# A macaron block on eight cores: the second tile's load in two halves, and another order of work on the last tile

## What was changed

At the start, tile B is split into two halves of 256 tokens, B1 and B2. B1 is loaded right behind A; the first slab is issued after the third piece of A instead of the third piece of B; B2 is loaded once the second of four parts of the second slab has landed, and the third slab once the last part has. The squares of A and of B1 are summed over the chunks by eight matmuls with ones, not by VectorE. Eight matmuls whose result is not used follow A's norm. The first two slabs run in the order A, B1, A, B1, B2, B2. ScalarE runs nothing between a Ln and its Exp in the schedule. The gains are loaded by ScalarE's queue.

At the end, the last square of E goes straight into a second matmul with ones; D's final products get a later priority than E's chain; three of E's eight final products run on GpSimd, with the gain put on x earlier by ScalarE; E's chunks are stored one by one, in turn by SyncE's and ScalarE's queues. A GpSimd product on a small tile runs near the start. The input is laid out in blocks that fit the halves. The rest of the block is as before.

```diff
-XPIECES = (("l", "r"), ("a",), ("a",), ("l",), ("r",))
+XPIECES = (("l", "r"), ("l", "r"), ("a",), ("l",), ("r",))
 
 HPIECES = (("a",), ("l", "r"), ("a",), ("l",), ("r",))
 WO_ORDER = (0, 1, 2, 4, 5, 6, 3, 7)
+
+
+XBLOCKS = (512, 256, 256, 512, 264, 256)
+
+STORE_ORDER = (0, 4, 1, 2, 5, 3, 7, 6)
+
+TAIL_SHARED = (4, 5, 6)
...
+        locked = False
...
+                    if locked and e == "act" and op.name != "exp":
+                        continue
...
+            if op.name == "ln":
+                locked = True
+            elif op.name == "exp":
+                locked = False
...
+    def part(self, name, lo, w, piece):
+
+        t = TileD(self.i)
+        t.name, t.W, t.tok0 = name, w, self.tok0 + lo
+        t.col, t.xcol = self.col + lo, self.xcol + lo
+        t.xpieces = t.pieces = (piece,)
+        t.sq = []
+        return t
...
-        def norm_accum(t, c):
+        def norm_accum(t, c, short=False):
+
             W = t.W
+            if short and c == DC - 1:
+                i = nxt("sq", NSQ)
+                S.add("act", lambda e, i=i, t=t, c=c: e.activation(out=sq[:, i, 0:t.W], in_=x_ap(t, c), func=AF.Square),
+                      reads=x_reg(t, c), writes=[("sq", i)], name="sq", cost=ns_act(W))
+                t.parts = [(sqf[:, t.sqf, 0:W], ("sqf", t.sqf)), (sq[:, i, 0:W], ("sq", i))]
+                return
             i = nxt("sq", NSQ)
             S.add("act", lambda e, i=i, t=t, c=c: e.activation(out=sq[:, i, 0:t.W], in_=x_ap(t, c), func=AF.Square),
                   reads=x_reg(t, c), writes=[("sq", i)], name="sq", cost=ns_act(W))
@@ -449,21 +489,28 @@
             else:
                 a, b = acc_ap(t), sq[:, i, 0:W]
                 rd = acc_reg(t) + [("sq", i)]
-            if c == DC - 1:
+            if c == DC - (2 if short else 1):
                 k = t.sqf = nxt("sqf", 2)
                 o, wr = sqf[:, k, 0:W], [("sqf", k)]
+                t.parts = [(o, ("sqf", k))]
             else:
                 o, wr = acc_ap(t), acc_reg(t)
             S.add("dve", lambda e, a=a, b=b, o=o: e.tensor_tensor(out=o, in0=a, in1=b, op=ALU.add),
                   reads=rd, writes=wr, name="sqadd", cost=160.0 + W / 1.92)
 
-        def norm_finish(t, gi, final=False, late=0.0, step=0.0):
+        def norm_finish(t, gi, final=False, late=0.0, step=0.0, shared=()):
+
             W = t.W
             bank = float_bank()
-            k = t.sqf
-            S.add("pe", lambda pe, bank=bank, k=k, W=W: pe.matmul(banks[bank][:, 0:W], lhsT=ones[:, :],
-                                                                rhs=sqf[:, k, 0:W], start=True, stop=True),
-                  reads=[("sqf", k), ("ones",)], writes=[("ps", bank)], name="ss", cost=ns_pe(W), floating=True)
+            n = len(t.parts)
+            for k, (r, reg) in enumerate(t.parts):
+                S.add("pe", lambda pe, bank=bank, r=r, k=k, n=n, W=W: pe.matmul(banks[bank][:, 0:W], lhsT=ones[:, :],
+                                                                              rhs=r, start=(k == 0), stop=(k == n - 1)),
+                      reads=[reg, ("ones",)], writes=[("ps", bank)], name="ss", cost=ns_pe(W), floating=True)
+            norm_apply(t, bank, gi, final, late, step, shared)
+
+        def norm_apply(t, bank, gi, final, late, step, shared=()):
+            W = t.W
             S.add("act", lambda e, t=t, bank=bank, W=W: e.activation(out=rstd_ap(t), in_=banks[bank][:, 0:W], func=AF.Ln,
                                                                      bias=epsb[:, 0:1], scale=1.0),
                   reads=[("ps", bank), ("eps",)], writes=rstd_reg(t), name="ln", cost=ns_act(W), table="ln")
@@ -471,22 +518,29 @@
                   reads=rstd_reg(t), writes=rstd_reg(t), name="exp", cost=ns_act(W), table="ln")
             for c in range(DC):
                 o = x_ap(t, c) if final else h_ap(t, c)
+                if c in shared:
+                    S.add("pool", lambda e, t=t, o=o: e.tensor_tensor(out=o, in0=o, in1=rstd_ap(t), op=ALU.mult),
+                          reads=x_reg(t, c) + rstd_reg(t), writes=x_reg(t, c), name="fin", cost=ns_pool(W))
+                    continue
                 S.add("dve", lambda e, t=t, c=c, gi=gi, o=o: e.scalar_tensor_tensor(
                     out=o, in0=x_ap(t, c), scalar=gains[:, gi, c:c + 1], in1=rstd_ap(t),
                     op0=ALU.mult, op1=ALU.mult),
                     reads=x_reg(t, c) + rstd_reg(t) + [("c_gains",)], writes=x_reg(t, c) if final else h_reg(t, c),
                     name="fin" if final else "napply", cost=ns_stt(W), late=late + step * c)
-                if final and c % 2 == 1:
-                    store_chunks(t, c // 2)
+                if final and not shared and c % 2 == 1:
+                    store_chunks(t, c - 1, 2)
+            if shared:
+                for k, c in enumerate(STORE_ORDER):
+                    store_chunks(t, c, 1, "act" if k % 2 else "sp")
             t.sq = []
 
-        def store_chunks(t, q):
-            o0 = t.tok0 * DC + 2 * q * t.W
-            S.add("sp", lambda e, t=t, q=q, o0=o0: e.dma_start(
-                out=outT[:, o0:o0 + 2 * t.W].rearrange("p (c w) -> p c w", c=2),
-                in_=xs[t.xslot][:, 2 * q:2 * q + 2, t.xcol:t.xcol + t.W]),
-                reads=x_reg(t, 2 * q) + x_reg(t, 2 * q + 1), writes=[("out", t.name, q)],
-                dma_key=("st", t.xslot, t.xcol, q), name="store", nbytes=128 * 8 * t.W)
+        def store_chunks(t, c, n, eng="sp"):
+            o0 = t.tok0 * DC + c * t.W
+            S.add(eng, lambda e, t=t, c=c, n=n, o0=o0: e.dma_start(
+                out=outT[:, o0:o0 + n * t.W].rearrange("p (c w) -> p c w", c=n),
+                in_=xs[t.xslot][:, c:c + n, t.xcol:t.xcol + t.W]),
+                reads=[r for k in range(n) for r in x_reg(t, c + k)], writes=[("out", t.name, c)],
+                dma_key=("st", t.xslot, c) if t.is_first else ("st", eng), name="store", nbytes=128 * 4 * n * t.W)
...
-        def gateup(k, tiles, skew, wide=(), hooks={}):
-
-            work = [(s, tiles[0]) for s in range(skew)]
+        def gateup(k, tiles, skew, wide=(), hooks={}, begin=0):
+
+            work = [(s, tiles[0]) for s in range(begin, skew)]
             for t in tiles[1:]:
-                work += [(s, t) for s in range(skew)]
+                work += [(s, t) for s in range(begin, skew)]
...
-        def down(k, tiles, after):
+        def down(k, tiles, after, tail=None):
+
             for half in range(2):
                 for t in tiles:
                     W = t.W
                     for d in range(4 * half, 4 * half + 4):
                         slot = get_slab(("dn", k, d))
                         bank = next_bank()
+                        reg = [r for fc in range(FC) for r in hid_reg(t, fc)] + ring_reg(slot)
                         mm_group(bank, W, [(ring[:, slot, fc * 128: fc * 128 + 128], hid_ap(t, fc)) for fc in range(FC)],
-                                 [r for fc in range(FC) for r in hid_reg(t, fc)] + ring_reg(slot), name="down")
+                                 reg, name="down", fine_reads=([reg] * FC if t is tail and half else None))
                         S.add("dve", lambda e, t=t, d=d, bank=bank, W=W: e.scalar_tensor_tensor(
                             out=x_ap(t, d), in0=banks[bank][:, 0:W], scalar=0.5, in1=x_ap(t, d),
                             op0=ALU.mult, op1=ALU.add),
                             reads=[("ps", bank)] + x_reg(t, d), writes=x_reg(t, d), name="xupd", cost=ns_stt(W))
-                        norm_accum(t, d)
+                        norm_accum(t, d, short=t is tail)
+                        if t is tail and d in TAIL_SHARED:
+                            S.add("act", lambda e, t=t, d=d: e.mul(out=x_ap(t, d), in_=x_ap(t, d), mul=gains[:, G_FINAL, d:d + 1]),
+                                  reads=x_reg(t, d) + [("c_gains",)], writes=x_reg(t, d), name="xg", cost=ns_act(W))
...
+        S.add("pool", lambda e: e.memset(t16p[:, :], 0.0), writes=[("t16p",)], name="warm", cost=100)
+        S.add("pool", lambda e: e.tensor_tensor(out=t16p[:, :], in0=t16p[:, :], in1=t16p[:, :], op=ALU.mult),
+              reads=[("t16p",)], writes=[("t16p",)], name="warm", cost=300)
...
+        def norm_by_pe(t, bank, late):
+
+            W = t.W
+            for c in range(DC):
+                i = nxt("sq", NSQ)
+                S.add("act", lambda e, i=i, c=c: e.activation(out=sq[:, i, 0:W], in_=x_ap(t, c), func=AF.Square),
+                      reads=x_reg(t, c), writes=[("sq", i)], name="sq", cost=ns_act(W))
+                S.add("pe", lambda pe, i=i, c=c: pe.matmul(banks[bank][:, 0:W], lhsT=ones[:, :], rhs=sq[:, i, 0:W],
+                                                         start=(c == 0), stop=(c == DC - 1)),
+                      reads=[("sq", i), ("ones",)], writes=[("ps", bank)], name="ss", cost=ns_pe(W), floating=True)
+            norm_apply(t, bank, G_FFN1, False, late, 0.0)
+            return i
+
```

(64 more changed lines are left out.)

## The program it belongs to

```python
D_MODEL = 1024; BATCH = 4; SEQ = 4096; D_CONV = D_POOL = 512; D_FF = 2816
CONV_WIDTH = 3; POOL_WINDOWS = (2, 4, 8, 16)

def swiglu(h, w_gate, w_up, w_down):
    return (jax.nn.silu(h @ w_gate) * (h @ w_up)) @ w_down

def reference(...):
    x = x + 0.5 * swiglu(rms_norm(x, norm_ffn1), ffn1_w_gate, ffn1_w_up, ffn1_w_down)
    h = rms_norm(x, norm_mix)
    v, gate_b, gate_c, u = split(h @ w_in)               # 4 x 512 columns
    y_a = gate_b * causal_depthwise_conv(gate_c * v, conv_w)
    pooled = trailing_mean(u, POOL_WINDOWS) - u           # 4 groups of 128 channels
    y_b = einsum("bsgc,gcd->bsgd", pooled, pool_w) * pool_scale
    x = x + concat([y_a, y_b]) @ w_out
    x = x + 0.5 * swiglu(rms_norm(x, norm_ffn2), ffn2_w_gate, ffn2_w_up, ffn2_w_down)
    return rms_norm(x, norm_final)
```

## Baseline

| what | before |
|---|---|
| time, median of 3 runs | 1137.92 us (1137.71 to 1138.27) |
| the profiled execution's own time | 1138.38 us |
| its span on the slowest core (core 1) | 1136.8 us |
| spans of all cores | 1132.8 to 1136.8 us |
| TensorE matmul busy | 1097.4 us, 97% of the span, 6280 instructions |
| VectorE, ScalarE, GpSimd busy | 416.4, 311.0, 50.5 us |
| chain that ended last | TensorE 95%, DMA 2%, VectorE 1% |

### Profiler output for the unedited kernel

The page is one execution under the profiler, slowest core; times in us unless marked ns, Lnnn a source line. Parts: engine busy times, 40 slices in busy tenths (PEclk is TensorE's granted clock), DMA queues, the critical chain, the costliest instruction groups (busy, mean ns, idle before and its releaser), DMA issues.

```text
span 1136.8 us, 17229 instructions; the slowest of 8 cores (1132.8 to 1136.8 us)
## 1 busy us (share of the span) xinstructions
PE 1097.4 (97%) x6280; PEld 613.7 (54%) x6280; DVE 416.4 (37%) x808; ACT 311.0 (27%) x626; POOL 50.5 (4%) x99
## 2 busy tenths in 40 slices
PE   1999999999999999999999999999999999999995
PEld 0444444444444444444446766676676576666654
DVE  4311121247774212132435222222877722222225
ACT  4211111125534114111236212112455421111112
POOL 1000000000000000000000000000000000000000
PEclk9999999999999999999999999999999999999998
DMA  8974332633562635326492762215709626322024
GB/s 185 171 127 80 55 58 41 112 65 60 99 108 54 112 74 125 54 49 103 86 204 105 114 124 52 52 28 90 122 1 144 117 40 111 71 54 54 12 52 150
DMA packets 23171, 99.93 MB, mean 88 GB/s; under 512 B 2736, under 2 KB 6960, under 8 KB 16944
## 3 DMA queue, kind: packets, MB, share of 16 engines
q0 software_dynamic: 13680, 81.93, 41.9%
q1 hardware_dynamic: 9408, 16.90, 4.6%
HBM read 172.32 MB, written 8.42 MB: 159 GB/s over the span
## 4 chain that ended last, share of the span: by engine, by line
PE 95%; DMA 2%; DVE 1%; ACT 0%; issue 0%; SPq 0%; DVEq 0%; ACTq 0%; POOLq 0%
PE ps L426 89%; PE ps L434 6%; DMA xs<-xT 1%; DVE hb L474 1%; DMA ring<-wst 1%; DVE xs L474 0%; SPq L708 0%; PE ps L464 0%; ACT rstd L470 0%; ACT silu L494 0%; ACT rstd L467 0%; DVE hid L497 0%; ACT sq L441 0%; DVE xs L680 0%; DVE acc L457 0%
## 5 line engine op out<-in xcount | busy, mean ns | idle before, releaser
L426 PE MATMUL ps<-hb,ring 128*128 128x512 bf16 (+2 forms) x3800 | 666.6, 337 | 1.4 <-DVE hid L497 1.0
L426 PEld LDWEIGHTS ps<-hb,ring 128*128 128x128 bf16 x3800 | 371.6, 98 | 290.3 <-issue 1.9
L426 PE MATMUL ps<-hid,ring 128*128 128x512 bf16 (+2 forms) x2040 | 357.6, 337 | 1.2 <-DVE xs L680 1.2
L497 DVE TENSOR_TENSOR hid<-silu,ps 128x512 bf16<-128x512 f32 (+2 forms) x220 | 127.6, 583 | 429.1 <-PE ps L426 393.5
L426 PEld LDWEIGHTS ps<-hid,ring 128*128 128x128 bf16 x2040 | 199.5, 98 | 156.8 <-issue 1.5
L494 ACT ACTIVATE silu<-ps 128x512 f32<-128x512 f32 (+2 forms) x220 | 112.6, 515 | 438.9 <-PE ps L426 409.7
L441 ACT ACTIVATE sq<-xs 128x512 bf16<-128x512 f32 (+2 forms) x160 | 84.6, 544 | 290.2 <-DVE xs L552 246.7
L552 DVE SCALAR_TENSOR_TENSOR xs<-ps,xs 128x512 f32<-128x512 f32 (+2 forms) x80 | 46.7, 586 | 166.9 <-PE ps L426 164.8
L407 POOL DMA_DIRECT2D ring<-wst x94 | 49.7, 533 | 1031.0 <-PE ps L426 824.4
L434 PE MATMUL ps<-hb,ring 128*128 128x512 bf16 (+2 forms) x360 | 69.8, 345 | 9.8 <-DMA ring<-wst 9.2
L474 DVE SCALAR_TENSOR_TENSOR hb<-xs,gains_sb,rstd 128x512 bf16<-128x512 f32 (+2 forms) x120 | 68.3, 641 | 10.3 <-ACT rstd L470 10.1
(11 more groups left out here) (34 smaller groups left out, 167.0 us busy)
## 6 DMA issues: line engine op xcount, KB each, us to landing
ring<-wst POOLq DMA_DIRECT2D x48, 1024.0 KB, 12.4
ring<-wst POOLq DMA_DIRECT2D x32, 704.0 KB, 6.4
xs<-xT SPq DMA_DIRECT2D x12, 512.0 KB, 10.0
ring<-wst POOLq DMA_DIRECT2D x8, 768.0 KB, 9.7
outT<-xs SPq DMA_DIRECT2D x12, 512.0 KB, 8.9
xs<-xT SPq DMA_DIRECT2D x4, 264.0 KB, 5.0
outT<-xs SPq DMA_DIRECT2D x4, 264.0 KB, 2.2
ring<-wst POOLq DMA_DIRECT2D x4, 256.0 KB, 7.8
```

Of the source, the lines that this page charges most:

```text
L426: ins = pe.matmul(banks[bank][:, 0:W], lhsT=l, rhs=r, start=(i == 0), stop=(i == n - 1))
L497: S.add("dve", lambda e, si=si, bu=bu, W=W, t=t, f=f: e.tensor_tensor(out=hid_ap(t, f), in0=silu[:, si, 0:W], in1=banks[bu][:, 0:W], op=AL ...
```

## Measured

Run time went down by 0.54%.

The changed kernel takes 1131.38 us (median of 6, 1130.89 to 1136.22) where the kernel before took 1138.23 us: 6.9 us less by the medians, a ratio of 0.9946 with a 95% interval of 0.9936 to 0.9956. It is faster, by 62% of the 11.0 us that were forecast, and 0.4 us above the range.

A forecast was written before the change was run, and what follows sets the result against it. TensorE, busy for 97% of the span, was taken as the bound, so gains lie only before its first and after its last matmul: 7.7 us plus 3.3 us, together 11.0, giving 1127.0 us, range 1122.5 to 1131.0.

The forecast's parts named there:

- the start: Up to TensorE's early matmuls: 7.0 us from an earlier first matmul, 2.7 from faster matmuls, less 2 for waits; net 7.7 us saved.
- the end: After the last matmul: earlier final work on tile E, a direct second sum and fewer VectorE products save 3.3 us together.
- the middle: Between first and last matmul: no saving, since TensorE is busy for 97% of the span.
- the first matmul: At the start: first slab issued earlier, behind A's third piece, so the first real matmul comes at 17.7 us, saving 7.0 us.
- The slow first matmuls: At the start: sums and eight idle matmuls take over the stretch of 16 matmuls at 0.38 us each, saving 2.7 us.
- waits on the second slab and the second half: At the start: second slab and B2 arrive just in time; 2 us taken off, narrower matmuls included.
- narrower matmuls: At the start: their cost is part of the 2 us taken off, together with waits on the second slab and B2.
- Putting the last tile ahead of the next to last: At the end: D's products hold VectorE until 1126.59 us and delay E by 2.1 us, which the change removes.
- The direct second sum: At the end: the direct second sum saves about 0.5 us.
- The products: At the end: five final products instead of eight on VectorE save 1.2 of 3.26 us, if GpSimd keeps up.
- The step that failed: At the end: the claim of 3.3 us saved, with half a microsecond kept back for GpSimd and D's remaining products.

## Afterwards

### Why the prediction was nearly right about the start and wrong about the end

**What was measured, and its cause.** The kernel went from 1138.23 to 1131.38 us, 6.9 us faster, where 11.0 us were forecast: 7.7 at the start, 3.3 at the end, and nothing in between. In the traces of the slowest cores the start gave 6.6 us, the middle 1.3 us, and the end lost 1.0 us. The end had gained 2.8 us by the time the stores had landed, and then lost 4 us, because GpSimd's late products put its drain at the end of the program. A drain is the instruction with which each engine closes the program block: SyncE, which waits for the stores, was done at 1125.9 us, GpSimd's drain at 1129.8, and the block closes when the last engine has drained. With the three products moved to VectorE and nothing else altered, the kernel took 1128.6 us where the changed kernel took 1132.68 and the kernel before 1139.22 on the same chip: 10.6 us faster than before. That this is close to the 11.0 that were forecast for both parts is luck in part, since the middle made good what the start fell short.

**The start: 6.6 us for 7.7, with two terms off.** The prediction put the first matmul at 17.7 us, counting that the first slab of weights would land 6.05 us after its issue as before, or a little later; it landed in 7.99 us, with the transfer of half of the second tile beside it, and the first matmul came at 19.37 where it came at 24.66 before. That term was 5.3 instead of 7.0 us. The slow first matmuls were gone, as forecast: 0.22 us each from 20.72 us on, where the kernel before took 0.38 us for each of its first 16; by these two rates that is worth 2.7 us. The forecast gave this to the sums on TensorE and the idle matmuls ahead of them; which of the two did it was not tried. For waits on the second slab and the second half, and for narrower matmuls, 2 us had been taken off; from the first matmul to the first one over 264 columns, in the second group of tiles, it was 580.42 us before and is 579.15 now, so 1.3 of the 2.7 us were left and, by difference, some 1.4 us had gone on these. The matmul over 264 columns came 6.6 us earlier (605.08 to 598.52).

**The middle: put at nothing, worth 1.3 us.** The prediction held that the change can act only before the first matmul and after the last one, since TensorE is busy for 97% of the span. But the last matmul came 7.8 us earlier (1124.46 to 1116.62), 1.3 us more than the start gave. Before, ScalarE ran a silu between the Ln and the Exp of the last tile's norm, with a table load of 1.28 us ahead of the silu and another ahead of the Exp, and TensorE waited 0.38 and 1.01 us on what came late behind them; now the Exp follows its Ln, and those waits are gone. So the 7.8 us at the last matmul agree with the 7.7 that were forecast for the start by luck. The changed kernel with the old end took 1130.65 us where the kernel before took 1138.62, 8.0 us less: that is the start and the middle together.

**The end: the terms up to the stores were nearly right.** Putting the last tile ahead of the next to last was to save 2.1 us: its update of x began 2.25 us after the last matmul before and 0.12 us after it now. The direct second sum was to save 0.5 us: from the end of that update to the sum it took 1.16 us before and 0.66 now. The products were to be 1.2 us shorter on VectorE, if GpSimd kept up. GpSimd did keep up, with 2.44 us for its three, but VectorE's five took 3.56 us beside it where eight had taken 3.26, so this term was a loss of 0.3 us and no gain. With all eight on VectorE they took 3.07 us. The three gains of that kernel, 2.1, 0.5 and 0.2 us, add up to the 2.8 us by which its end was shorter.

The Trainium skill bears on this in "GPSIMD Engine Reference", section "Specifications": GpSimd's interfaces to SBUF are shared with VectorE, with contention when VectorE reads two inputs from SBUF. The trace agrees: 0.94 to 1.04 us for a VectorE product beside GpSimd, 0.47 us for one behind it. In section "Engine selection" the same page advises VectorE for elementwise products and calls GpSimd about half as fast with two inputs; the trace has 2.44 us for three GpSimd products, beside VectorE's, against 1.08 us for the same three on VectorE.

**The step that failed.** The prediction held that the end saves 3.3 us. It took the last product and the last store for what sets the end, and asked of GpSimd only how fast it multiplies. What it left out, and so put at nothing, was the closing of the block. In the profile of before GpSimd's drain was there to be read, 13.7 us long, but it began at 1081.4 us, behind the last slab's issue, and was over 40 us before the end. The change moved the end of GpSimd's last work to 1121.76 us, and the drain with it: it was over 8.1 us later, and 4 us after SyncE. The end became 13.4 us from the last matmul instead of 12.3; without GpSimd's products it was 9.5 us (1116.31 to 1125.8), and with the old end 12.2.

**How it was told apart.** On the kernel with all eight products on VectorE, which took 1127.42 us at its lowest, one GpSimd product of 128x16, of 0.22 us and used by nobody, behind the last product raised the time to 1132.97 us, and placed at the last Exp, 3.8 us earlier, to 1130.18 us. In all three kernels that have late GpSimd work the drain was over 8.0 to 8.1 us after the end of that work. VectorE's eight products took 3.1 us with and without the small product, and SyncE was done 6.3 to 6.7 us after their start, so neither the stores nor contention on SBUF explain the 4 us.

**What stays open.** What GpSimd does in the 8 us is not shown by any row. That its drain is longer behind a transfer it issued (11.6 to 15.1 us in the kernels without late work) than behind a product is seen; whether that is the wait for the slab's transfer was not tried. Nor was the new order of Ln and Exp tried by itself.

### What to carry to other kernels

Before giving the last work of a kernel to an engine that stood idle there, read each engine's closing drain in the trace: an engine that is off the path at its last instruction can be on it at the closing of the program. Here GpSimd's drain was over some 8 us after its last product, whether that was three of 128x256 or one of 128x16. By that number, and it is an estimate, work that GpSimd ends more than 8 us before the stores have landed would have cost nothing here; no run placed it so early. When a profile names a releaser that had long been done, as TensorE here, list all the engines' last instructions and take the one that was still busy. And before a gain at the last instruction is put down to one part of a change, look for a matmul halfway that shows how much of it was there already: here 1.3 of 7.8 us were not.

### What the runs showed of the hardware

GpSimd's drain at the end of the program was over 8.0 to 8.1 us after the end of its last product in three kernels, for three products of 128x256 as for one of 128x16. Where no product followed, it took 11.6 to 15.1 us, begun at its last slab issue. In the changed kernel the drains of SyncE, ScalarE and TensorE took 7, 115 and 297 ns.

Five VectorE products of 128x256 with two inputs took 3.56 us with three of GpSimd's beside them, and eight took 3.07 us alone: in this shape help from GpSimd made VectorE's own part longer. Beside a GpSimd product one took 0.94 to 1.04 us, alone 0.47 us.

In the kernel before, the first 16 matmuls took 0.38 us each and the next 24 0.22 us each, behind a TensorE that had run one matmul until then. The 0.38 is a mean: from 25.05 to 29.74 us the weight loads, one for each matmul of 512 columns, start 0.43 us apart, which is 1.2 columns in a nanosecond, the pace of the lower level of 1.2 GHz. The granted clock is shown as 1.00, the level of 2.4 GHz, in both stretches, so this record does not tell them apart.
